# High and low halves of the activations side by side in the up-projections of four feed-forward blocks

### What is the reference?

```python
def conv_ffn(x, w_up, conv_w, conv_b, w_down):      # FFN 0 and 1
    u = x @ w_up
    s = u.shape[1]
    half = CONV_W // 2
    up = jnp.pad(u, ((0, 0), (half, half), (0, 0)))
    c = conv_b
    for j in range(CONV_W):
        c = c + conv_w[j] * up[:, j:j + s]
    g, val = c[..., :FFN_HIDDEN], c[..., FFN_HIDDEN:]
    return (jax.nn.gelu(g) * val) @ w_down

def swiglu(x, w_gu, w_down):                        # FFN 2 and 3
    gate, up = jnp.split(x @ w_gu, 2, axis=-1)
    return (jax.nn.silu(gate) * up) @ w_down
```

### Which lines change?

act_hi and act_lo become halves of one tensor. For each chunk of an up-projection, one matmul with the high weights takes both halves (512 columns, a whole PSUM bank), and one with the low weights takes the high half into the second 256 columns. The sum of hi x lo and lo x hi then stands in columns 256 to 511. ScalarE copies these into SBUF, and VectorE adds them to the first 256 columns. Taps, middle tap, SiLU and product read that sum in SBUF. In the convolution blocks ScalarE and not VectorE makes the high half of the hidden activations; VectorE treats gate first and then value. In the SwiGLU blocks VectorE's split of the next weights moves behind the hidden activations.

```diff
--- before.py
+++ after.py
@@ -196,8 +196,8 @@
         resid = sb("resid", [P, TT, D])
         normed = sb("normed", [P, TT, D])
-        act_hi = sb("act_hi", [P, KC, SEQ], F32R)
-        act_lo = sb("act_lo", [P, KC, SEQ], F32R)
+        act_hl = sb("act_hl", [P, KC, 2, SEQ], F32R)
+        act_hi, act_lo = act_hl[:, :, 0, :], act_hl[:, :, 1, :]
         raw_u = sb("raw_u", [P, 2, 2048])
         hi_u = sb("hi_u", [P, 2, 2048], F32R)
         lo_u = sb("lo_u", [P, 2, 2048], F32R)
@@ -245,6 +245,8 @@
         VROWS = [(V_NORM, 64), (V_FFN1, 34), (V_POSK, 32), (V_CW, 88), (V_CW + 88, 88), (V_CW + 176, 88), (V_CB, 88)]
         cg, cv, gg, hf = (ar(512 * i, 2, SEQ) for i in range(4))
+        cross = ar(2048, 2, 2, SEQ)
+        up_sum = ar(3072, 2, 2, SEQ)
         def u_slot(t, u):
             return t[:, u % 2, :]
@@ -574,6 +576,11 @@
                 pe.matmul(o, s_hi, m_lo, start=False, stop=False)
                 return pe.matmul(o, s_lo, m_hi, start=False, stop=stop)
+            def mm_beside(bank, n, s_hi, s_lo, m_hl, start, stop):
+
+                pe.matmul(psum[0:n, bank, :], s_hi, m_hl.rearrange("p a t -> p (a t)"), start=start, stop=False)
+                return pe.matmul(psum[0:n, bank, SEQ:], s_lo, m_hl[:, 0, :], start=False, stop=stop)
+
             def keep_warm(n, bank=5):
                 for _ in range(n):
@@ -662,16 +669,13 @@
                     unit_ready(u)
                     if not isinstance(t, int) or t >= 2:
-                        if f < 2:
-                            pe.wait_ge(S("tap_b"), g * 2 - 2)
-                        else:
-                            pe.wait_ge(S("hid_hi_done"), g - 1)
+                        pe.wait_ge(S("up_sum"), g * 2 - 2)
                     if n < P:
                         hi, lo = up_view(hi_u, slot, 0, 2 * n), up_view(lo_u, slot, 0, 2 * n)
                         for k in range(KC):
-                            mm = mm3(psum[0:2 * n, 4 + 2 * slot, 0:SEQ], hi[:, k, :], lo[:, k, :],
-                                     act_hi[:, k, :], act_lo[:, k, :], k == 0, k == KC - 1)
+                            mm = mm_beside(4 + 2 * slot, 2 * n, hi[:, k, :], lo[:, k, :], act_hl[:, k],
+                                           k == 0, k == KC - 1)
                         mm.then_inc(S("used_u"), 1)
                         return
                     views = [(up_view(hi_u, slot, s, n), up_view(lo_u, slot, s, n)) for s in range(2)]
@@ -683,8 +687,8 @@
                         if first and s == 0:
                             pe.wait_ge(S("act_lo"), 8 * i + k + 1)
                         hi, lo = views[s]
-                        mm = mm3(psum[0:n, 4 + 2 * slot + s, 0:SEQ], hi[:, k, :], lo[:, k, :],
-                                 act_hi[:, k, :], act_lo[:, k, :], k == 0, k == KC - 1)
+                        mm = mm_beside(4 + 2 * slot + s, n, hi[:, k, :], lo[:, k, :], act_hl[:, k],
+                                       k == 0, k == KC - 1)
                         if k == KC - 1:
                             mm.then_inc(S("gate_up" if s == 0 else "used_u"), 1)
@@ -1228,36 +1232,53 @@
                     at = (lambda x: x) if b is None else (lambda x: b * 2 + x)
                     g, u = FT * f + t, U_OF_FFN[f] + t
                     looped_or_late = b is not None or g >= 2
-                    if n < P:
-                        act.wait_ge(S("used_u"), u + 1)
-                    else:
-
-                        act.wait_ge(S("gate_up"), at(g + 1 - (f == 3)))
+                    at2 = (lambda x: x) if b is None else (lambda x: b * 4 + x)
+
+                    def cross_out(part):
+
+                        if n < P or part:
+                            act.wait_ge(S("used_u"), at(u + 1))
+                        else:
+                            act.wait_ge(S("gate_up"), at(g + 1 - (f == 3)))
+                        act.activation(cross[:, slot, part, :], psum[:, 4 + 2 * slot + part, SEQ:], ACT.Copy)\
+                            .then_inc(S("cross_out"), 2 if n < P else 1)
+
+                    def conv_mid(part, buf):
+
+                        act.wait_ge(S("up_sum"), at2(2 * g + part + 1))
+                        w = at(V_CW + (f * 3 + 1) * 44 + part * FT + t)
+                        c = at(V_CB + f * 44 + part * FT + t)
+                        act.activation(buf[0:n, slot, :], up_sum[0:n, slot, part, :], ACT.Identity,
+                                       scale=vecs[0:n, bass.ds(w, 1)], bias=vecs[0:n, bass.ds(c, 1)])\
+                            .then_inc(S("conv_mid"), 1)
+
+                    cross_out(0)
                     if f < 2:
                         if looped_or_late:
-                            act.wait_ge(S("hid_lo_done"), at(g - 1))
-                        for s, buf in ((0, cg), (1, cv)):
-                            if s:
-                                act.wait_ge(S("used_u"), at(u + 1))
-                            w = at(V_CW + (f * 3 + 1) * 44 + s * FT + t)
-                            c = at(V_CB + f * 44 + s * FT + t)
-                            act.activation(buf[0:n, slot, :], psum[0:n, 4 + 2 * slot + s, 0:SEQ], ACT.Identity,
-                                           scale=vecs[0:n, bass.ds(w, 1)], bias=vecs[0:n, bass.ds(c, 1)])\
-                                .then_inc(S("conv_mid"), 1)
+                            act.wait_ge(S("hidden"), at(g - 1))
+                        conv_mid(0, cg)
+                        cross_out(1)
+                        act.wait_ge(S("tap_b"), at2(2 * g + 1))
+                        act.activation(gg[0:n, slot, :], cg[0:n, slot, :], ACT.Gelu_apprx_tanh).then_inc(S("gated"), 1)
+                        conv_mid(1, cv)
                     else:
                         act.wait_ge(S("hid_hi_done"), at(g - 1))
+                        act.wait_ge(S("up_sum"), at2(2 * g + (2 if n < P else 1)))
                         r = slice(n, 2 * n) if n < P else slice(0, P)
-                        act.activation(gg[r, slot, :], psum[0:n, 4 + 2 * slot, 0:SEQ], ACT.Silu)\
-                            .then_inc(S("gated"), 1)
+                        act.activation(gg[r, slot, :], up_sum[0:n, slot, 0, :], ACT.Silu).then_inc(S("gated"), 1)
+                        if n == P:
+                            cross_out(1)
                     if b is not None:
                         split_u_looped(b, u + 2)
                     elif t < 20:
                         split_u(u + 2)
                     if f < 2:
-                        act.wait_ge(S("tap_b"), b * 4 + 2 * g + 1 if b is not None else 2 * g + 1)
-                        act.activation(gg[0:n, slot, :], cg[0:n, slot, :], ACT.Gelu_apprx_tanh).then_inc(S("gated"), 1)
+                        act.wait_ge(S("hidden"), at(g + 1))
+                        if looped_or_late:
+                            act.wait_ge(S("used_d"), at(g - 1))
+                        act.activation(hid_hi[0:n, slot, :], hf[0:n, slot, :], ACT.Copy).then_inc(S("hid_hi_done"), 1)
                     if b is not None or t + 1 < FT:
                         split_d(g + 1, b)
@@ -1633,38 +1654,53 @@
                     at = (lambda x: x) if b is None else (lambda x: b * 2 + x)
                     at2 = (lambda x: x) if b is None else (lambda x: b * 4 + x)
                     g, u = FT * f + t, U_OF_FFN[f] + t
+                    def sum_up(part):
+
+                        last = n < P
+                        dve.wait_ge(S("cross_out"), at2(2 * g + (2 if last else part + 1)))
+                        dve.tensor_tensor(up_sum[:, slot, part, :], psum[:, 4 + 2 * slot + part, 0:SEQ],
+                                          cross[:, slot, part, :], ALU.add).then_inc(S("up_sum"), 2 if last else 1)
+
+                    def taps(part, buf):
+
+                        for tap, name in ((0, "tap_a"), (2, "tap_b")):
+                            dve.wait_ge(S("conv_mid" if tap == 0 else "tap_a"), at2(2 * g + part + 1))
+                            w = at(V_CW + (f * 3 + tap) * 44 + part * FT + t)
+                            o = slice(1, SEQ) if tap == 0 else slice(0, SEQ - 1)
+                            x = slice(0, SEQ - 1) if tap == 0 else slice(1, SEQ)
+                            dve.scalar_tensor_tensor(buf[0:n, slot, o], up_sum[0:n, slot, part, x],
+                                                     vecs[0:n, bass.ds(w, 1)], buf[0:n, slot, o],
+                                                     ALU.mult, ALU.add).then_inc(S(name), 1)
+
+                    sum_up(0)
                     if f < 2:
-
-                        for tap, name in ((0, "tap_a"), (2, "tap_b")):
-                            for s, buf in ((0, cg), (1, cv)):
-                                dve.wait_ge(S("conv_mid" if tap == 0 else "tap_a"), at2(2 * g + s + 1))
-                                w = at(V_CW + (f * 3 + tap) * 44 + s * FT + t)
-                                o = slice(1, SEQ) if tap == 0 else slice(0, SEQ - 1)
```

(44 more changed lines are left out.)

### Where does the old version spend its time?

The page is one execution under the profiler, slowest core; times in us unless marked ns, Lnnn a source line. Parts: engine busy times, 40 slices in busy tenths (PEclk is TensorE's granted clock), DMA queues, the critical chain, the costliest instruction groups (busy, mean ns, idle before and its releaser), DMA issues.

```text
span 1248.5 us, 21444 instructions
## 1 busy us (share of the span) xinstructions
PE 1201.6 (96%) x7972; PEld 1066.3 (85%) x7985; DVE 765.5 (61%) x1075; ACT 599.8 (48%) x913; POOL 60.0 (5%) x89
## 2 busy tenths in 40 slices
PE   7999999999999899999999999999999999999997
PEld 6856999998797679999987999998986777999996
DVE  4854877776645568777767555555645656554554
ACT  5454555444444845455445433435564445443342
POOL 0201000000200110000001000001000210000000
PEclk9999999999999999999999999999999999999999
DMA  6504666566353046565564656653673014766661
GB/s 218 172 16 152 202 186 191 179 185 194 108 196 135 1 153 208 179 201 180 175 184 135 193 177 185 196 165 86 188 225 113 1 35 136 204 200 179 177 182 43
DMA packets 237986, 194.59 MB, mean 156 GB/s; under 512 B 11214, under 2 KB 219696, under 8 KB 237936
## 3 DMA queue, kind: packets, MB, share of 16 engines
q1 hardware_dynamic: 237856, 193.88, 51.2%
q10 hardware_dynamic: 80, 0.03, 0.0%
HBM read 192.84 MB, written 1.05 MB: 155 GB/s over the span
## 4 chain that ended last, share of the span: by engine, by line
PE 87%; DVE 5%; ACT 3%; DMA 2%; issue 1%; POOL 1%; SPq 0%; POOLq 0%; ACTq 0%; DVEq 0%
PE psum L573 26%; PE psum L574 25%; PE psum L575 25%; PE psum L873 1%; DVE lo_u L1559 1%; PE psum L1077 1%; PE psum L805 1%; PE psum L804 1%; PE psum L895 1%; PE psum L1034 1%; POOL st L504 1%; DVE resid L1620 1%; DMA raw_u<-in_mla_w_ukv 1%; DMA raw_u<-in_mla_w_dq 0%; DVE normed L1616 0%
## 5 line engine op out<-in xcount | busy, mean ns | idle before, releaser
L573 PE MATMUL psum<-act_hi,hi_u 128*128 128x256 f32 x1712 | 486.3, 284 | 5.5 <-DVE lo_u L1559 2.1
L574 PE MATMUL psum<-act_lo,hi_u 128*128 128x256 f32 x1712 | 484.4, 283 | 0.0
L575 PE MATMUL psum<-act_hi,lo_u 128*128 128x256 f32 x1712 | 484.4, 283 | 0.0
L1576 DVE TENSOR_TENSOR lo_u<-raw_u,hi_u 128x2048 fp32r<-128x2048 f32 (+3 forms) x122 | 273.7, 2244 | 252.5 <-ACT hi_u L1176 153.5
L573 PEld LDWEIGHTS psum<-act_hi,hi_u 128*128 128x128 f32 x1712 | 326.8, 191 | 12.9 <-issue 9.3
L574 PEld LDWEIGHTS psum<-act_lo,hi_u 128*128 128x128 f32 x1712 | 326.9, 191 | 3.3
L575 PEld LDWEIGHTS psum<-act_hi,lo_u 128*128 128x128 f32 x1712 | 326.8, 191 | 0.0
L1176 ACT ACTIVATE hi_u<-raw_u 128x2048 fp32r<-128x2048 f32 x72 | 137.7, 1913 | 88.5 <-PE psum L575 88.5
L573 PE MATMUL psum<-hi_d,hid_hi 128*128 128x512 f32 (+1 forms) x352 | 138.5, 393 | 1.4 <-DVE hid_lo L1666 1.4
L574 PE MATMUL psum<-lo_d,hid_hi 128*128 128x512 f32 (+1 forms) x352 | 138.0, 392 | 0.0
L575 PE MATMUL psum<-hi_d,hid_lo 128*128 128x512 f32 (+1 forms) x352 | 137.0, 389 | 0.0
(11 more groups left out here) (233 smaller groups left out, 1191.0 us busy)
## 6 DMA issues: line engine op xcount, KB each, us to landing
raw_u<-in_ffn_w_up SPq DMA_DIRECT2D x88, 512.0 KB, 5.5
raw_d<-in_ffn_w_down SPq DMA_DIRECT2D x86, 512.0 KB, 3.4
raw_u<-in_ffn_w_gu SPq DMA_DIRECT2D x84, 512.0 KB, 5.6
raw_u<-in_diff_w_qkv SPq DMA_DIRECT2D x24, 512.0 KB, 4.5
raw_u<-in_w_in SPq DMA_DIRECT2D x24, 512.0 KB, 4.0
raw_u<-in_mla_w_o SPq DMA_DIRECT2D x8, 512.0 KB, 3.7
raw_u<-in_diff_w_o SPq DMA_DIRECT2D x8, 512.0 KB, 3.7
raw_u<-in_w_out SPq DMA_DIRECT2D x8, 512.0 KB, 3.9
```

The source lines that it names most:

```text
L573: pe.matmul(o, s_hi, m_hi, start=start, stop=False)
L574: pe.matmul(o, s_hi, m_lo, start=False, stop=False)
L575: return pe.matmul(o, s_lo, m_hi, start=False, stop=stop)
L1576: dve.tensor_tensor(v[0], v[1], v[2].bitcast(F32), ALU.subtract).then_inc(S("lo_u_done"), 1)
```

### How fast was the old version?

| what | before |
|---|---|
| median of 3 runs | 1252.55 us |
| span of the profiled execution | 1248.5 us |
| TensorE matmul busy | 1201.6 us (96%) |
| VectorE busy | 765.5 us (61%) |
| ScalarE busy | 599.8 us (48%) |
| chain that ended last | PE 87%, DVE 5%, ACT 3%, DMA 2% |
| VectorE lo_u subtraction in a convolution block, starts | 250.59, 259.10, 267.60 us |
| VectorE waits ahead of lo_u in the last SwiGLU block | 3.88 us a tile |
| VectorE lo_d subtraction (raw_d minus hi_d), mean | 1219 ns |
| ScalarE middle tap (line 1245, from PSUM), mean | 564 ns |

### What happened to the run time?

Run time went up by 2.0%.

The changed kernel takes 1278.38 us (median of 4 runs, 1275.18 to 1279.43) beside 1252.51 us for the kernel before. The ratio is 1.0199, with a 95% interval of 1.0186 to 1.0212: 25.9 us slower.

A forecast was written before the change was run, and what follows sets the result against it. The prediction took TensorE to bound the feed-forward blocks, with VectorE setting the pace in the convolution blocks after the change. 1252.5 - 7 (SwiGLU blocks) + 12 (convolution blocks) = 1257 us, range 1241 to 1270 us.

The forecast's parts named there:

- plus 12 us for both: Convolution blocks: VectorE sets the pace, 20 tiles at plus 0.2 us plus about 2 us exposed, plus 6 us in each.
- The gain on TensorE: Up-projections: a chunk falls from 0.36 to 0.35 us, 0.2 us a tile, about 17 us over 88 tiles.
- The SwiGLU blocks: Two SwiGLU blocks: sums and copies fit into VectorE's waits; 4 us gained each, less about 0.5 us, minus 7 us.
- The turn of VectorE in the convolution blocks: Convolution blocks: VectorE alternates with ScalarE, about 8.7 us a tile, over TensorE's 8.3 us, and sets the pace.
- The first term: VectorE's tile in the convolution blocks: two sums with their middle taps on ScalarE take 2.3 us.
- The third term: VectorE's tile in the convolution blocks: the two subtractions and the low half take 3.4 us.
- The second term: VectorE's tile in the convolution blocks: taps and product take 2.8 us, plus some 0.2 us waiting for ScalarE's hi_u.
- First and last tile: Convolution blocks: about 2 us more in each block, where the first and the last tile are exposed.
- The other side: Convolution blocks: chain fits under 8.3 us, most of TensorE's gain stays, 1238 us; chance of faster 0.27.

### Why was the prediction wrong?

The main cause of the measured outcome: in the two convolution blocks VectorE and ScalarE wait for each other in a ring of 9.09 us a tile, longer than the 8.50 us of TensorE before and its 8.38 us now. The ring runs from VectorE's sum for gate to ScalarE's middle tap of it, VectorE's two outer taps, the sum and the middle tap for value, the split of the next up weights on ScalarE and then on VectorE (lo_u), the low half of the hidden activations, the split of the next down weights (lo_d), and the next sum. With one dependence of that ring cut (the middle tap reads ScalarE's own copy of the cross terms and not the sum, which leaves the main product out of it), with the number and order of instructions kept, the kernel took 1246.48 us in place of 1278.38 us. The forecast had the place, the mechanism and the direction right and the size wrong: plus 4.5 us forecast, plus 25.9 us measured, outside its range of 1241 to 1270 us. In the profiled executions the convolution blocks lost 14.1 and 15.4 us where plus 12 us for both had been forecast, and the SwiGLU blocks gained 5.2 us where 7 us had been.

**The gain on TensorE, forecast 0.2 us a tile and 17 us in all: too large.** A chunk was to fall from 0.36 to 0.35 us, and sixteen times 0.01 us was then rounded up to 0.2 us. In the SwiGLU blocks, where nothing else binds, a tile went from 8.50 to 8.38 us. The timeline of TensorE in the last one shows the pair:

```profile
1185.10 0.28 PE L582 MATMUL psum<-act_hl,lo_u 128*128 128x256 f32 x1
1185.21 0.40 PE L581 MATMUL psum<-act_hl,hi_u 128*128 128x512 f32 x1
1185.44 0.28 PE L582 MATMUL psum<-act_hl,lo_u 128*128 128x256 f32 x1
1185.56 0.40 PE L581 MATMUL psum<-act_hl,hi_u 128*128 128x512 f32 x1
1185.80 0.28 PE L582 MATMUL psum<-act_hl,lo_u 128*128 128x256 f32 x1
```

The joined matmul holds the pipe 0.23 or 0.24 us before the next starts, nearly as long as two of 0.12 us. The mean over 112 of them in a SwiGLU block is 0.236 us, and 0.117 us for the 256-column one behind it: 0.353 us a chunk in place of 0.360 us. The 1392 chunks at 0.0074 us give 10.3 us, and with the new matmuls alone, without the copies and the sums, the kernel took 1241.31 us beside 1251.57 us, 10.3 us less. The Trainium skill, page "TensorE: Matmul & The Clock Gate", section "Wait — 56ns, not 53.3ns?", gives a warm matmul its columns at 2.4 GHz and a fixed 2.5 ns; by it, joining two would save 2.5 ns a chunk, an estimate of 3.5 us in all. The trace of before has 120 ns for 256 columns at a granted clock of 1.00, 13 ns over their 107 ns at 2.4 GHz, and the measured gain of 10 us decides.

**The SwiGLU blocks, forecast to gain 7 us together: right in kind.** The profiles have minus 2.95 and minus 2.25 us, 5.2 us. Copy and sum hid there, as forecast; the shortfall is the smaller gain on TensorE. With the change in these blocks alone the kernel took 1248.9 us beside 1251.57 us.

**The turn of VectorE in the convolution blocks, forecast about 8.7 us: this step failed.** That VectorE would alternate with ScalarE and set the pace was right. Its terms against the timeline of the changed kernel:

| term | forecast us | measured us |
|---|---|---|
| two sums, each with its middle tap | 2.3 | 1.35 + 1.34 = 2.69 |
| four taps, product, wait for hi_u | 2.8 + 0.2 | 1.03 + 1.15 + 0.55 = 2.73 |
| lo_u, low half, lo_d | 3.4 | 2.21 + 0.33 + 1.13 = 3.67 |
| sum | 8.7 | 9.09 |

The first term took the middle tap from SBUF at 0.40 to 0.56 us, which with its other parts gives 2.24 to 2.56 us, and stood near the low end of that; the middle tap takes 0.60 us, and the handovers to and from it 0.18 and 0.15 us. The third term was added up wrongly from durations that the timeline of before already had: 2.22 us, 0.34 us and 1.14 us from start to start are 3.7 us. The second term was too large by 0.27 us and hid as much of the other two. Small errors count here, because the turn matters only by what it exceeds 8.5 us: 0.2 us forecast and 0.59 us measured. Over 20 tiles the forecast had 4 us in each block; the trace has 18 turns of 9.10 us in each, 10.8 us more than 18 of 8.50 us. The loop of two tiles has a part in it: the same ring made one full turn outside the loop in 8.58 us (last section). Who paces is shown by the changed kernel with the joined matmul cut in two again: TensorE then needs 0.12 us more a tile, and the convolution blocks kept 211.3 and 212.6 us.

The Trainium skill, page "ScalarE: Activation LUTs", section "What ACT_TABLE_LOAD costs", gives an activation with immediate scale and bias 186 ns and 0.833 ns an element, and some 93 ns more for each of the two that is read from memory. The middle tap reads both, an estimate of 0.59 us for 256 elements. The trace agrees: 0.60 us for the middle tap from SBUF, and 0.56 us for it from PSUM before.

**First and last tile, forecast 2 us a block: too small.** 14.1 us less 10.8 us leave 3.3 us in the first convolution block, and 15.4 us less 10.8 us leave 4.6 us in the second. At the last tile of the first TensorE waits 2.42 us for the low half; before it waited 0.70 us. At the end of the second the granted clock was 0.87 (677.53 to 687.53 us), where it was 1.00 in the same stretch of the first; that may be the 1.3 us between the two, and was not tried.

**The other side, 1238 us if the ring stayed under 8.3 us: not met as the kernel stands, but near for an order with a shorter ring.** With all copies and sums, both sums first and value's copy ahead of gate's middle tap, the kernel took 1245.06 us, 0.57% less than before. Its convolution blocks (196.35 and 196.66 us) still lie 2.0 and 2.3 us above those of the kernel with the new matmuls alone. In each of them TensorE waits twice for the low half, 2.4 and 2.8 us in all, where it waits 0.7 us with the matmuls alone.

### What carries over to other kernels?

An engine that is busy 65% of the time can still set the pace: where two engines hand a tile to and fro, add up the whole ring, durations, handovers and what stands ahead in each queue, and hold that sum against the pace of the engine that bounds the kernel. Splitting one PSUM result in two that must be summed puts a new step ahead of every reader; let the sums of all parts be made before the first reader, and the copies stand ahead of anything that waits for a sum. With both sums made first, moving one copy ahead of one middle tap was worth 28 us here (1272.89 to 1245.06 us). When two orders give the same pace, as the changed kernel and the one with both sums first did with 9.09 us a tile, compare their rings stretch by stretch before holding the order to be of no matter.

### What was not expected of the hardware?

The steps of the ring run faster outside the loop of two tiles. The last tile of the first convolution block of the changed kernel, VectorE and ScalarE from the timeline of all engines:

```profile
321.50 0.42 DVE L1661 TENSOR_TENSOR arena<-psum,arena 128x256 f32<-128x256 f32 x1
...
322.01 0.60 ACT L1251 ACTIVATE arena<-arena,vecs 128x256 f32<-128x256 f32 x1 [1.42 <-DVE arena L1661]
...
322.64 1.00 DVE L1671 SCALAR_TENSOR_TENSOR arena<-arena,vecs 128x255 f32<-128x255 f32 x2 [0.73 <-ACT arena L1251]
...
325.69 0.43 DVE L1682 TENSOR_TENSOR arena<-arena 128x256 f32<-128x256 f32 x1
```

From the start of gate's sum to the start of the product are 4.19 us here and 255.49 - 250.62 = 4.87 us in the loop, with sums and middle taps of the same length. Here the middle tap starts 0.09 us after the sum's end and the tap 0.03 us after the middle tap's; in the loop 0.18 and 0.15 us. In the loop the taps and middle taps take their weights from an address that is computed from the loop's counter. Other instructions in the loop also wait for a semaphore value that is computed from the counter, but have fixed addresses; they start 0.03 to 0.04 us after the end of what they wait for (lo_u after hi_u at 256.04 us, the high half after the product at 255.95 us). So the computed address is the likely cost; that was argued from these rows and not tried.

Not all of the 0.68 us lies on the ring, because value's taps run beside ScalarE's split of the next weights. One full turn of the ring stands outside the loop, at the second tile of the same block, from VectorE's timeline:

```profile
138.25 2.29 DVE L1597 TENSOR_TENSOR lo_u<-raw_u,hi_u 128x2048 fp32r<-128x2048 f32 x1 [0.34 <-ACT hi_u L1174]
...
146.83 2.29 DVE L1597 TENSOR_TENSOR lo_u<-raw_u,hi_u 128x2048 fp32r<-128x2048 f32 x1 [0.34 <-ACT hi_u L1174]
```

It takes 8.58 us. So 0.5 us of the 9.09 us goes with the loop; without it the ring would be 0.2 us longer than the 8.38 us of TensorE, by these rows.
